# A second limit on how far ahead the weight stream is issued

## The edit

From the first slot of branch 0 on, SyncE also waits, before it issues slot s, for the landing of slot s-2. Slots, order, places in the ring and the work of all other engines stay as they are.

```diff
+AHEAD = 2
...
                 n, kts, cols = SLOTS[name]
                 if ROOM_AFTER[s]:
                     sp.wait_ge(slot_used, ROOM_AFTER[s])
+                if s >= AT["branch0", 0]:
+                    sp.wait_ge(slot_landed[(s - AHEAD) % LANDINGS], 16 * ((s - AHEAD) // LANDINGS + 1))
                 dst, src = ring[:, PLACE[s]:PLACE[s] + kts * cols], source[name]
                 if name in PAIRED:
                     sp.dma_start(dst, src[:, k]).then_inc(slot_landed[s % LANDINGS], 16)
```

## The program it belongs to

```python
h = rmsnorm(x, norm_g)
proj = h @ w_in
(c_q, c_kv, k_rope, z_a, u_b, z_b, q_c, k_c, v_c, gate_lr, z_c, gates) = jnp.split(proj, _split_points(), axis=-1)
y_a = mla_branch(c_q, c_kv, k_rope, ...) * jax.nn.silu(z_a)
y_b = pool_branch(u_b, pool_w, pool_scale) * jax.nn.silu(z_b)
y_c = gla_branch(q_c, k_c, v_c, gate_lr, ...) * jax.nn.silu(z_c)
ys = jnp.stack([y_a, y_b, y_c], axis=2)
p = jnp.einsum('bsnw,nwd->bsnd', ys, w_branch)
g = jax.nn.sigmoid(gates.reshape(B, S, N_BRANCH, D) + b_merge)
merged = jnp.sum(g * p, axis=2)
return rmsnorm(x + merged @ w_out, final_norm)
```

## Where the time went without the edit

| what | before |
|---|---|
| time, median of three | 495.06 us |
| time of the profiled execution | 493.97 us |
| its span, slowest core (4) | 492.2 us |
| spans of all cores | 488.2 to 492.2 us |
| moved by the DMA engines | 162.99 MB, mean 331 GB/s |
| PE busy | 319.2 us (65%) |

### Its profile

The page is one execution under the profiler, slowest core; times in us unless marked ns, Lnnn a source line. Parts: engine busy times, 40 slices in busy tenths (PEclk is TensorE's granted clock), DMA queues, the critical chain, the costliest instruction groups (busy, mean ns, idle before and its releaser), DMA issues.

```text
span 492.2 us, 4896 instructions; the slowest of 8 cores (488.2 to 492.2 us)
## 1 busy us (share of the span) xinstructions
PE 319.2 (65%) x2250; PEld 144.1 (29%) x2250; DVE 37.5 (8%) x84; ACT 38.2 (8%) x71; POOL 31.0 (6%) x79
## 2 busy tenths in 40 slices
PE   0699987674766362695715555799995456545555
PEld 0664433332321121231312111387672111101001
DVE  0240000001100000000100000240121001010000
ACT  2310300002000000100000000260000000000000
POOL 0288100000100000000000000000000000000000
PEclk9999998987767586797867877699999565767556
DMA  8999999999999999999999999999999999999991
GB/s 256 341 343 335 346 345 346 343 353 344 353 303 354 334 353 338 343 349 345 346 338 348 339 346 335 329 337 348 338 330 321 346 345 346 349 342 340 344 321 37
DMA packets 15367, 162.99 MB, mean 331 GB/s; under 512 B 1625, under 2 KB 3038, under 8 KB 8174
## 3 DMA queue, kind: packets, MB, share of 16 engines
q1 hardware_dynamic: 14720, 162.27, 96.5%
q10 hardware_dynamic: 626, 0.40, 0.3%
HBM read 162.41 MB, written 0.26 MB: 331 GB/s over the span
## 4 chain that ended last, share of the span: by engine, by line
DMA 50%; PE 27%; issue 20%; DVE 1%; SPq 1%; ACT 1%; POOL 0%; POOLq 0%; DVEq 0%; ACTq 0%
DMA ring<-w_in_dram 39%; PE bank L566 6%; DMA ring<-mla_w_uv_dram 5%; PE bank L426 5%; DMA ring<-mla_w_uq_dram 4%; PE bank L394 3%; DMA x_tok<-x_dram 2%; PE bank L366 2%; PE bank L346 2%; PE bank L399 1%; PE bank L562 1%; PE bank L420 1%; PE bank L382 1%; PE bank L506 1%; SPq L322 1%
## 5 line engine op out<-in xcount | busy, mean ns | idle before, releaser
L426 PE MATMUL bank<-ring,h_own 128*32 128x512 f32 x384 | 74.3, 848 | 0.0
L420 PE MATMUL bank<-h_all,ring 128*16 128x256 f32 x32 | 15.2, 575 | 80.0 <-DMA ring<-w_in_dram 80.0
L394 PE MATMUL bank<-ring,h_all 128*128 128x512 f32 x64 | 38.4, 685 | 14.7 <-DMA ring<-w_in_dram 13.5
L625 PE MATMUL bank<-ring,h_all 128*32 128x512 f32 x112 | 22.8, 964 | 16.8 <-DMA ring<-w_out_dram 16.3
L426 PEld LDWEIGHTS bank<-ring,h_own 128*32 128x32 f32 x384 | 21.8, 154 | 37.6 <-issue 37.3
L566 PE MATMUL bank<-h_all,ring 128*128 128x256 f32 x128 | 30.9, 396 | 0.0
L420 PEld LDWEIGHTS bank<-h_all,ring 128*16 128x16 f32 x32 | 2.0, 104 | 88.6 <-DMA ring<-w_in_dram 83.6
L422 PE MATMUL bank<-ring,h_own 128*32 128x256 f32 x128 | 27.8, 592 | 0.0
L566 PEld LDWEIGHTS bank<-h_all,ring 128*128 128x128 f32 x128 | 24.5, 197 | 5.0 <-issue 1.8
L366 PE MATMUL bank<-rstd_diag,x_tok 128*128 128x128 f32 x64 | 10.0, 335 | 16.4 <-DVE rstd_diag L747 16.4
L346 PE MATMUL bank<-ring,yaT 128*32 128x512 f32 x64 | 13.8, 1008 | 10.2 <-DMA ring<-w_branch_dram 10.2
(11 more groups left out here) (188 smaller groups left out, 245.6 us busy)
## 6 DMA issues: line engine op xcount, KB each, us to landing
ring<-w_in_dram SPq DMA_DIRECT2D x16, 3592.0 KB, 24.4
ring<-w_in_dram SPq DMA_DIRECT2D x16, 2080.0 KB, 23.1
ring<-w_branch_dram SPq DMA_DIRECT2D x12, 2048.0 KB, 26.7
ring<-w_in_dram SPq DMA_DIRECT2D x16, 1024.0 KB, 20.3
ring<-w_out_dram SPq DMA_DIRECT2D x7, 2048.0 KB, 28.1
ring<-mla_w_uq_dram SPq DMA_DIRECT2D x4, 768.0 KB, 16.3
x_tok<-x_dram SPq DMA_DIRECT2D x2, 1024.0 KB, 9.2
ring<-mla_w_ukT_dram SPq DMA_DIRECT2D x1, 2048.0 KB, 24.8
```

What stands on the lines that cost most here:

```text
L394: mm(bank[tb], tokens, w[:, LORA:2 * LORA], start=first, stop=end)
L420: mm(bank[LR_BANK][0:G_RANK, 0:SEQ], w[:, 0:G_RANK], hT[:, kt, :], start=first, stop=end)
L426: last = mm(bank[GATE_BANKS[n]][group(j), :], h_own[:, kt, :], w[:, at:at + NCOL], start=first, stop=end)
L625: last = mm(bank[OUT_BANK][group(j), :], mT[:, kt % 4, group(kt // 4)], w[:, t, j * NCOL:(j + 1) * NCOL], start=False, stop=False)
```

## Measured

Change in run time: +0.9%.

The kernel with the change takes 499.95 us (median of six runs, 497.31 to 501.93) against 495.24 us before (six runs, 494.12 to 497.37): a ratio of 1.009, with a 95% interval of 1.0054 to 1.0126. It is slower by some 4.5 us, outside the range that was given. Of the twelve runs of the kernel with the wait in the middle alone, two (503.35 and 504.09 us) were in a slower state, with two cores at a granted clock of 0.76 to 0.78, and its figures leave them out.

The account below looks back on a forecast made before the run. The prediction took the weight stream to bound the changed stretch; 0 us from the straggler and 0 to 2 us, say +0.4, from passed lag gave 495.4 us, 8 times in 10 between 492.8 and 499.0.

Parts of the forecast that it names:

- What bounds the stretch: From 400 to 470 us the weight stream sets the pace: load engines busy 0.98 to 1.03 at 338 to 357 GB/s.
- SyncE's waiting costs nothing by itself: In the changed stretch SyncE now waits in another place, which was said to add no time by itself.
- When slot s-2 lands, slot s-1 is still queued, 6.1 us of work: Over the last 17 slots, one slot of 2048 KB at 342 GB/s stays queued at each issue, 6.1 us of work.
- From a trigger to the first bytes takes under 2 us, so the queue should stay fed: At each held issue, first bytes come in under 2 us, as a 128 KB store lands in 1.8 us; queue stays fed.
- At the end slot 75 holds 3.1 us, still more than 2: At the last slots, the 1024 KB of slot 75 give 3.1 us of queued work, still more than the 2 needed.
- 0 to 2 us lost where lag passes between engines: Loss where lag passes between engines or a TensorE stall meets the shallower queue: 0 to 2 us, say +0.4 us.
- The straggler: At the end, the last two or so of 16 engines, some 6 us behind, gain nothing when others rest: 0 us.
- the prediction's own rival: Engines share one limit, the laggard catches up, most of the 6 us tail goes: near 491; faster by over 0.2%: 0.2.
- The slowest engine has work queued before and after the change and sets the end: In the changed stretch the slowest engine never runs dry and sets the end; only engines over 4 us ahead idle.

## Afterwards

### Why the prediction was wrong

It said 495.4 us, no change to speak of, for a kernel that then took 499.95 against 495.24. Slots are counted from 0: the change acts from slot 60, the first of branch 0, to slot 76, the last; slots 58 and 59 ahead of it and 75 and 76 at the end have 1024 KB, the others from 60 on 2048 KB.

**What bounds the stretch: right.** The weight stream does. From 380 us on TensorE's waits for slots grew by 5.2 us on the slowest core of the trace, and the time followed the stream. That SyncE's waiting costs nothing by itself was right too: with three slots outstanding it waits for as many landings, and no cost is to be measured.

**"When slot s-2 lands, slot s-1 is still queued, 6.1 us of work": this step failed first, at the entry.** It holds for slots of 2048 KB behind slots of 2048 KB. The first slot of branch 0 waits for slot 58, and what is queued then is slot 59, of 1024 KB: 3.1 us of work at 342 GB/s, and less for an engine that runs ahead of the slowest, for which the landing waits. When slot 60 was issued, 2 to 12 of the 16 engines of a core (7 on the average) had finished slot 59 as well and stood idle. With the landing wait before these first two slots alone the kernel took 497.27 us against 495.42 (ratio 1.0038, interval 1.0015 to 1.0062), and the core that ended last moved 236 and 170 GB/s for four microseconds where some 340 are usual.

**"From a trigger to the first bytes takes under 2 us, so the queue should stay fed": the bytes were timed and the speed was not.** The 1.8 us came from a store of 128 KB. The first packet does start 1.0 to 1.3 us after the landing, but in a kernel with one slot outstanding in the middle the rate after a restart was 0, 47, 190 and 386 GB/s in four successive microseconds, and some 420 from then on (average of all cores). Each restart costs about 3 us (8.3 us a slot where 2048 KB at 393 GB/s need 5.3). That is all that a 1024 KB slot, 3.1 us, can hide. The Trainium skill, DMA: Bandwidth & Descriptors, section "Anatomy of one DMA — SWDGE (gpsimd) path", gives a fixed cost of about 2.0 us, of setup and completion, for a DMA that GpSimd issues. The slots here are issued by SyncE; the 2.2 us by which each grew when nothing was queued behind it are near that figure, and no run here shows that the cause is the same.

**"At the end slot 75 holds 3.1 us, still more than 2": failed for the same reason.** Slot 76 now goes out only when the slowest engine has landed slot 74. The slowest core showed 131 and 74 GB/s, then 315 once more, at a place where before everything had been issued long ago; from slot 74 to 76 went 6.3 us and not 5.2. With the wait before these two slots alone the kernel took 497.06 us (ratio 1.0026, interval 0.9996 to 1.0055), and with the wait everywhere but before the first two slots, so in the middle and at the end, 496.94 against 493.77 (ratio 1.0056, interval 1.0035 to 1.0077).

**"0 to 2 us lost where lag passes between engines", +0.4 us taken as likely: this was the only term of the sum above nothing, and its size was too small.** Two slots outstanding in the middle add 1.5 us to the average core from slot 61 to 74 (79.4 to 80.9 us), which lies inside 0 to 2, and 3.3 us to the worst one (80.8 to 84.1), which does not, and it is the slowest core that is timed. With the wait in the middle alone the kernel's ratio was 1.0023 (0.9994 to 1.0053), +1.1 us, not clear of no change by itself. What the worst cores lose there is not plain idling of their load engines: their share is 0.96 to 1.00 while the rate falls from some 345 to between 314 and 335 GB/s, as packets of the same size take longer (785 ns on average on core 4, 744 before, for packets of 4 KB and more between 405 and 475 us). That depth does it is shown, since three outstanding give back 343 to 345 GB/s on every core. The cores that lost were those whose 16 engines reported a slot 3.2 to 5.1 us apart; those with 1.6 to 3.0 us kept 338 GB/s and more. Why neighbouring cores fall behind together is open. The entry and the end, +1.7 and +1.1 us in the trace, stood in the sum with nothing, and they are more of the loss than the middle.

**The straggler, "it gains nothing when the others rest", hence 0 us: the mechanism was wrong and the term came out small.** The slowest engine did gain. With the wait at the entry slot 59 landed 2.5 us after slot 58 on every core, while other engines had nothing queued, against 3.5 us before (average; 3.2 to 4.0): 64 KB an engine in 2.5 us is 26 GB/s and not 21. In the kernel with one slot outstanding a core whose engines restart together moved 393 GB/s, 24.6 GB/s an engine. So the first half of the prediction's own rival, that the laggard catches up, came true. Its second half, a shorter time, did not: slots 60 and 61 behind the restart took 7.3 and 7.5 us where they had taken 6.0 and 6.1, more than the 1.0 us that was gained. The spread of the reports over the middle went from 5.4 to 2.7 us, and the leaders gave up their lead while the last report came later. "The slowest engine has work queued before and after the change and sets the end" holds for the moment of the issue, but slot 59 was done 2.5 us later, and the stream is back at its rate only after about 3. The records do not name the engines, so how much each of them idled is not shown.

**The main cause.** The change holds each issue back until the slowest engine has landed slot s-2. Then only one slot is left in the queue, less the lead of the faster engines, and the new slot needs about 3 us to come to full speed. One slot more in the queue takes the loss away: with three outstanding the kernel took 496.09 us against 495.42, ratio 1.0004 (0.9979 to 1.003), with SyncE waiting for landings 17 times as in the full change. One slot less, and that in the middle alone, makes it 30 us: 524.23 against 493.77. The loss of two outstanding splits into 0.38% at the entry, where the queued slot is a short one, and 0.56% in the middle and at the end.

### What to carry to other kernels

A limit on how far ahead a stream is issued is to be counted in microseconds of queued work on the engine that is furthest ahead, not in slots, and it is too tight wherever the slot behind the trigger is a short one. Here 3.1 us of queued work was too little, 6.1 us was marginal and cost part of the cores some per cent of their rate, and three slots outstanding, 9 to 12 us of queued work (6.1 us at the issue of slot 60), cost nothing that could be measured. What has to be covered is the restart, 3 us here, and the lead of the fastest engine on the slowest, 3 to 8 us here before the change. The time of a small transfer tells when the first bytes come, not when the stream is back at speed; the windows after a forced restart tell that.

### What was not expected of the hardware

A restart is a ramp and not a step: after 1.0 to 1.3 us without a packet, the rate climbed over 47, 190 and 386 GB/s in the second, third and fourth microsecond from the landing, and to some 420 in the fifth.

With one slot outstanding on all eight cores, the core that ended last moved 393 GB/s between restarts, and all cores some 420 in the fifth to seventh microsecond from a landing, against 342 to 346 in the steady stream. So the steady rate is not a ceiling of a core's own load engines. The HBM Reference of the Trainium skill, section "Specifications (TRN2)", says that two cores share the bandwidth of one domain, about 358 GB/s each when both stream and about 425 GB/s for one alone; 342 to 346 and 420 agree with that in kind, and no run here had a core streaming by itself.

In the kernels with two slots outstanding in the middle, neighbours fell behind together: cores 0 and 1 with 315 and 314 GB/s and cores 4 and 5 with 333 and 325 in one, cores 4 and 5 with 332 and 326 in another, cores 0 to 3 with 318 to 335 in a third, while the rest moved 338 to 346. These were the cores with the widest spread of their engines. Why it is neighbours no run tells, and which cores are hit changed from kernel to kernel. Shared bandwidth that goes to whoever has more requests queued would be one way.

The 16 engines of a core reported one slot 3.4 to 7.7 us apart in the kernel before (median of each core), more than half a slot, and 0.4 to 0.6 us apart once each slot had to wait for the one before. Two landing waits at the entry alone brought them from 5.0 us (slot 58, average of the cores) to 1.4 (slot 60), and over the slots behind them, without a wait, they came to 2.6 us (slot 74).
